# The output projection of one block and the first stage of the next in one program

**Trace summary.** How to read it: one execution, slowest core, us unless ns; L and a number is a source line. 1 busy time by engine, 2 the same in 40 slices (tenths; PEclk the granted TensorE clock), 3 DMA queues, 4 the chain that set the end, 5 groups by cost and what they waited for, 6 DMA issues and landing times. The chain is left out here.

```text
span 1224.2 us, 17230 instructions; the slowest of 8 cores (1209.8 to 1224.2 us)
## 1 busy us (share of the span) xinstructions
PE 1077.1 (88%) x6947; PEld 938.4 (77%) x6947; DVE 663.0 (54%) x1230; ACT 392.2 (32%) x729; POOL 220.8 (18%) x346
## 2 busy tenths in 40 slices
PE   3799999999999488987889968799998599989987
PEld 2378998789979377775768858398888468989987
DVE  3644223365317399987464462599969751124421
ACT  3343233325337367778142230300000243011101
POOL 1000000000015399200060000028882000000000
PEclk9899999999999699999589989899999788999999
DMA  9664322323210100000270048033047100758754
GB/s 291 209 167 143 104 77 80 103 85 97 74 55 1 33 1 1 1 1 1 78 235 1 1 123 294 1 144 132 1 156 262 65 1 1 256 180 296 278 197 152
DMA packets 23070, 133.95 MB, mean 109 GB/s; under 512 B 3952, under 2 KB 4800, under 8 KB 17104
## 3 DMA queue, kind: packets, MB, share of 16 engines
q1 hardware_dynamic: 21008, 128.54, 31.5%
q10 hardware_dynamic: 1760, 4.31, 1.2%
q0 software_dynamic: 224, 0.01, 0.1%
HBM read 131.80 MB, written 0.52 MB: 108 GB/s over the span
## 5 line engine op out<-in xcount | busy, mean ns | idle before, releaser
L549 DVE TENSOR_TENSOR w_in_low<-w_in_ring,w_in_high 128x1024 fp32r<-128x1024 f32 (+2 forms) x52 | 61.3, 1186 | 157.6 <-ACT w_in_high L438 157.4
L359 PE MATMUL ps<-w_in_high,h_split 128*128 128x256 f32 x672 | 146.1, 285 | 0.0
L359 PEld LDWEIGHTS ps<-w_in_high,h_split 128*128 128x128 f32 x672 | 114.3, 194 | 0.1
L1631 PE MATMUL ps<-own_h_T,weight_ring 128*128 128x130 f32 (+1 forms) x704 | 88.2, 288 | 1.2 <-DVEq L2213 1.2
L1631 PEld LDWEIGHTS ps<-own_h_T,weight_ring 128*128 128x128 f32 x704 | 87.1, 193 | 2.3 <-DVEq L2213 1.4
L438 ACT CAST w_in_high<-w_in_ring 128x1024 fp32r<-128x1024 f32 (+2 forms) x52 | 52.8, 1018 | 112.1 <-DMA w_in_ring<-in_w_in 112.1
L1631 PE MATMUL ps<-h_T,weight_ring 128*128 128x130 f32 x704 | 80.7, 278 | 3.7 <-DVE h_T L2291 3.7
L364 PE MATMUL ps<-h_split,w_in_high 128*128 128x512 f32 (+2 forms) x288 | 82.4, 394 | 1.6 <-DVE h_split L542 1.6
L1631 PEld LDWEIGHTS ps<-h_T,weight_ring 128*128 128x128 f32 x704 | 80.5, 194 | 3.9 <-DVE h_T L2291 3.9
L364 PEld LDWEIGHTS ps<-h_split,w_in_high 128*128 128x128 f32 (+2 forms) x288 | 51.9, 180 | 16.0 <-issue 1.8
L359 PE MATMUL ps<-w_in_low,h_split 128*128 128x256 f32 x224 | 64.1, 286 | 0.0
(11 more groups left out here) (425 smaller groups left out, 2334.9 us busy)
## 6 DMA issues: line engine op xcount, KB each, us to landing
weight_ring<-in_win SPq DMA_DIRECT2D x12, 2048.0 KB, 9.2
w_in_ring<-in_w_in SPq DMA_DIRECT2D x44, 512.0 KB, 5.5
weight_ring<-in_up SPq DMA_DIRECT2D x11, 2048.0 KB, 9.0
weight_ring<-in_down SPq DMA_DIRECT2D x8, 1408.0 KB, 7.3
w_mod_shift_scale<-in_w_mod SPq DMA_DIRECT2D x3, 2048.0 KB, 22.1
w_mod_gate<-in_w_mod SPq DMA_DIRECT2D x4, 1024.0 KB, 9.6
w_out<-in_w_out SPq DMA_DIRECT2D x2, 2048.0 KB, 14.6
stream<-in_x SPq DMA_DIRECT2D x1, 4096.0 KB, 32.2
```

The costliest lines, as they stand in the source:

```text
L359: mm = nc.tensor.matmul(ps[:, b + i // 2, WIDE * (i % 2):WIDE * (i % 2 + 1)], h[:, k, P * i:P * (i + 1)], w, start=start, stop=stop)
L549: nc.vector.tensor_tensor(w_tile(w_parts_in[1], v, k0, k1), w_tile(w_ring, v, k0, k1), w_tile(w_parts_in[0], v, k0, k1).bitcast(F32), ALU. ...
L1631: mm = nc.tensor.matmul(ps[:, b + j // 2, width * (j % 2):width * (j % 2 + 1)], w[:, k, P * j:P * (j + 1)], x[:, k, first:first + width], ...
```

**Starting point.**

| | before |
|---|---|
| median of 2 runs | 1223.87 us (1222.51 to 1225.24) |
| profiled execution, its own time | 1226.0 us |
| its span, slowest core (core 5) | 1224.2 us |
| spans of the eight cores | 1209.8 to 1224.2 us |
| mean granted TensorE clock, by core | 0.94 to 0.95 |
| PE busy in the span | 1077.1 us (88%) |
| DVE busy | 663.0 us (54%) |
| ACT busy | 392.2 us (32%) |
| squares of the own columns, ACT L1891 | 1.27 us |
| root of their mean, ACT L1895; reciprocal, DVE L2023 | 0.40 us; 1.15 us |
| copy of one turned tile out of PSUM, ACT L1899 or DVE L2016 | 1.01 or 1.22 us |

**Reference program.**

```python
def hybrid_layer(x, ...):
    ...
    y = jnp.concatenate([y_m, y_a, y_s], axis=-1) @ w_out
    return x + gate[:, None] * rmsnorm(y, g_post)

def rms_norm(x, g):
    xf = x.astype(jnp.float32)
    y = xf * lax.rsqrt(jnp.mean(xf * xf, axis=-1, keepdims=True) + EPS)
    return (y * g.astype(jnp.float32)).astype(x.dtype)
# second block: x = [meta_tokens, first block's output]; h = rms_norm(x, mix_norm_g); proj = h @ w_in
```

**Modification.** The two programs become one, without the barrier. Each stream tile is normed one by one as soon as it is finished, into buffers of its own that lie in places come free. The meta tile is turned after output tile 1 and tile 0 after output tile 2, between the products of the projection; tiles 1 to 6 follow after the last product, then the own and the previous rows, and then tile 7 and the sum of squares. ScalarE copies tiles 8 (meta) and 0 to 4 out of PSUM, VectorE 5 to 7. The root of each tile's mean square is taken alone, where one instruction did all nine. All loads are issued by SyncE: the weight ring starts when the last output tile has been multiplied, `chan`, `kiw` and `ffn_cols` follow its first piece, and the others follow its third, the rope tables after tile 7 has been turned. The rest of the output stage's code is moved into the functions `output_pe`, `output_act`, `output_dve`, `output_pool` and `output_sp` as it was.

```diff
-        y_parts = at("y_high", 17920, TT, KT, P, dtype=F32R), at("y_low", 31248, TT, KT, P, dtype=F32R)
+        y_high_tiles = [at(f"y_high{i}", 17920 + D * i, KT, P, dtype=F32R) for i in range(TT)]
+        y_low_tiles = at("y_low", 31248, TT, KT, P, dtype=F32R)
...
-        n_scrap = at("norm_scrap", 30208, D)
-        nss, nrt, nrs = (at(f"norm_{n}", 43456 + 16 * i, 16) for i, n in enumerate(("ss", "rt", "rs")))
+        hb_rows = at("normed_rows", 42544, D)
+        cleared, n_rec, n_hb, out_done = sem("cleared"), sem("n_rec"), sem("n_hb"), sem("out_done")
+        nss, nrt, nrs = (at(f"norm_{n}", 30208 + 16 * i, 16) for i, n in enumerate(("ss", "rt", "rs")))
...
-        hb = at("normed_rows", 39360, 2, D)
+        rows_of_tile = [at(f"normed_rows_{i}", 17920 + D * i, D)[:, :] for i in range(4)]
+        hb_late = post[:, :]
+        hb = {TT: hb_rows[:, :], 0: hb_late, 1: rows_of_tile[0], 2: hb_rows[:, :], 3: hb_late, 4: rows_of_tile[1],
+              5: rows_of_tile[2], 6: rows_of_tile[3], 7: hb_rows[:, :]}
+        HB_AFTER_TILE = {1: 1, 4: 2, 5: 3, 6: 4}
+        HB_AFTER_TURN = {2: f"T{TT}", 3: "T0", 7: "T2"}
...
-        SS_AT = 4
-        order = (["OWN", "PREV"] + [f"T{i}" for i in range(SS_AT)] + ["SS"] + [f"T{i}" for i in range(SS_AT, TT + 1)] + ["QI", "KI0", "KI1", "WI", "SQI", "SKI0", "SKI1"]
+        first_units = [(f"T{TT}", 2), ("T0", 3), ("T1", 0), ("T2", 2), ("T3", 3), ("T4", 0), ("T5", 1), ("T6", 2), ("OWN", 3),
+                       ("PREV", 0), ("T7", 1), ("SS", 2)]
+        order = (["QI", "KI0", "KI1", "WI", "SQI", "SKI0", "SKI1"]
                  + [f"DOT{h}" for h in range(NI + 1)] + ["HS"] + ["UG0", "HB0", "UA0", "HB1", "UG1", "HB2", "UA1", "HB3"]
                  + ["K00", "K01", "HB4", "K10", "HB5", "K11", "V0", "V1", "V2",
                     "SK00", "SK01", "SK10", "SK11", "Q0", "Q1", "GA0", "SQ0", "SQ1", "GA1", "GB0", "GB1", "CS",
                     "LM", "CV"])
         unit = {}
         used = [0] * 4
+        for name, s in first_units:
+            unit[name] = (s, used[s])
+            used[s] += 1
         for n, name in enumerate(order):
-            unit[name] = (n % 4, used[n % 4])
-            used[n % 4] += 1
+            unit[name] = ((n + 3) % 4, used[(n + 3) % 4])
+            used[(n + 3) % 4] += 1
...
+        def rows_to_columns(pe, name):
+            s, turn = unit[name]
+            if turn:
+                pe.wait_ge(unit_free[s], turn)
+            x = hb[int(name[1:])] if name[0] == "T" else dict(OWN=own, PREV=prev)[name][:, :]
+            for k in range(KT):
+                tr = nc.tensor.transpose(ps[:, 2 * s + k // 4, P * (k % 4):P * (k % 4 + 1)], x[:, P * k:P * (k + 1)], ident)
+            tr.then_inc(unit_full[s], 1)
+        def columns_kept(engine, copy, i):
+            filled(engine, f"T{i}")
+            src = bank(f"T{i}").rearrange("p b (k t) -> p (b k) t", t=P)
+            if i < TT:
+                copy(hT[:, :, META + P * i:META + P * (i + 1)], src).then_inc(free(f"T{i}"), 1)
+            else:
+                copy(hT[:, :, 0:META], src[:, :, P - META:P]).then_inc(free(f"T{i}"), 1)
...
+                mm.then_inc(o_full, 1)
+                if 1 <= i <= 2:
+                    pe.wait_ge(cleared, 1)
+                    pe.wait_ge(yT_free, 2 * TT)
+                    pe.wait_ge(n_hb, i)
+                    rows_to_columns(pe, f"T{TT if i == 1 else 0}")
...
+            for handle in used_up:
+                pool.sem_clear(handle)
+            pool.sem_inc(cleared, 1)
...
+            def stream_squares(i):
+                if i == TT:
+                    act.wait_ge(meta_in, 16)
+                else:
+                    act.wait_ge(f_vec, 2 * i + 3)
+                nc.scalar.activation(o_scrap[:, 0, :], stream[:, i, :], ACT.Square, accum_out=nss[:, i:i + 1]).then_inc(n_sq, 1)
+                act.wait_ge(n_sq, done.up())
+                nc.scalar.activation(nrt[:, i:i + 1], nss[:, i:i + 1], ACT.Sqrt, scale=1.0 / D, bias=eps_col).then_inc(n_rt, 1)
+            done = Count()
+            for i in range(TT):
+                if i:
+                    act.wait_ge(o_ss, i)
+                stream_squares(i - 1 if i else TT)
+                act.wait_ge(o_full, i + 1)
+                y = ps[:, 2 * (i % 2):2 * (i % 2) + 2, :]
+                if i:
+                    act.wait_ge(eo_rt, i)
+                nc.scalar.activation(o_scrap[:, 0, :].rearrange("p (b n) -> p b n", b=2), y, ACT.Square,
+                                     accum_out=oss[:, i:i + 1]).then_inc(o_ss, 1)
+                act.wait_ge(o_ss, i + 1)
+                nc.scalar.activation(ort[:, i:i + 1], oss[:, i:i + 1], ACT.Sqrt, scale=1.0 / D,
+                                     bias=eps_col).then_inc(eo_rt, 1)
+            act.wait_ge(cleared, 1)
+            for i in (TT, 0, 1, 2):
+                columns_kept(act, nc.scalar.copy, i)
+            act.wait_ge(o_ss, TT)
+            stream_squares(TT - 1)
...
+            def normed(j):
+                turn = 1 if j == TT else j + 2
+                dve.wait_ge(n_rt, turn)
+                nc.vector.reciprocal(nrs[:, j:j + 1], nrt[:, j:j + 1]).then_inc(n_rec, 1)
+                dve.wait_ge(n_rec, turn)
+                if j == TT:
+                    dve.wait_ge(gain_in, 16)
+                if j in HB_AFTER_TILE:
+                    dve.wait_ge(o_full, HB_AFTER_TILE[j])
+                if j in HB_AFTER_TURN:
+                    dve.wait_ge(cleared, 1)
+                    filled(dve, HB_AFTER_TURN[j])
+                nc.vector.scalar_tensor_tensor(hb[j], stream[:, j, :], nrs[:, j:j + 1], n_gain[:, :], ALU.mult,
+                                               ALU.mult).then_inc(n_hb, 1)
+            nc.vector.tensor_scalar(prev[:, :], stream[:, TT, :], place[:, 2 * TT:2 * TT + 1], None, ALU.mult).then_inc(own_vec, 1)
+            for i in range(TT):
+                normed(i - 1 if i else TT)
+                y = ps[:, 2 * (i % 2):2 * (i % 2) + 2, :]
+                dve.wait_ge(eo_rt, i + 1)
...
+            normed(TT - 1)
         with nc.Block() as block:
             @block.sync
             def _(sp):
-                sp.dma_start(kiw[:, :, :], a["kiw"]).then_inc(kiw_in, 16)
+                output_sp(sp)
+                sp.wait_ge(o_full, TT)
+                sp.wait_ge(cleared, 1)
                 for c, (name, j) in enumerate(parts_of):
+                    if c == 1:
+                        sp.dma_start(chan[:, :, :], a["chan"]).then_inc(chan_in, 16)
+                        sp.dma_start(kiw[:, :, :], a["kiw"]).then_inc(kiw_in, 16)
+                        sp.dma_start(ffn_cols[:, :, :], a["ffn_cols"]).then_inc(chan_in, 16)
+                    if c == SLOTS:
+                        sp.dma_start(same_row[:, :], a["same_row"]).then_inc(mask_in, 16)
+                        sp.dma_start(halo_meta, a["halo_meta"]).then_inc(mask_in, 16)
+                        sp.dma_start(tries[:, :], a["tries"]).then_inc(mask_in, 16)
+                        sp.dma_start(worth, a["worth"]).then_inc(mask_in, 16)
+                        sp.dma_start(halo_mask[:, :], a["halo_mask"]).then_inc(mask_in, 16)
+                        filled(sp, "T7")
+                        sp.dma_start(half_ones[:, :], a["half_ones"]).then_inc(mask_in, 16)
+                        sp.dma_start(rope[:, :, :], a["rope"]).then_inc(rope_in, 16)
+                        sp.dma_start(own_rope[:, :, :], a["own_rope"]).then_inc(rope_in, 16)
+                        sp.dma_start(key_mask[:, :], a["key_mask"]).then_inc(mask_in, 16)
...
-                transposed("OWN", own)
-                transposed("PREV", prev)
-                for i in range(TT + 1):
-                    if i == SS_AT:
-                        pe.wait_ge(own_sq_done, 1)
-                        sum_rows("SS", own_sq, R)
-                    pe.wait_ge(n_hb, i + 1)
-                    transposed(f"T{i}", hb[:, i % 2, :])
+                output_pe(pe)
+                pe.wait_ge(o_free, TT - 1)
+                for i in range(1, 7):
+                    if i == 5:
+                        pe.wait_ge(o_free, TT)
+                    pe.wait_ge(n_hb, i + 2)
+                    rows_to_columns(pe, f"T{i}")
+                pe.wait_ge(own_vec, 2 * TT + 1)
+                rows_to_columns(pe, "OWN")
+                rows_to_columns(pe, "PREV")
+                pe.wait_ge(n_hb, TT + 1)
+                rows_to_columns(pe, "T7")
+                pe.wait_ge(own_sq_done, 1)
+                sum_rows("SS", own_sq, R)
                 pe.wait_ge(h_own, KT)
...
+                output_pool(pool)
+                filled(pool, "T7")
...
-                act.dma_start(chan[:, :, :], a["chan"]).then_inc(chan_in, 16)
-                act.dma_start(ffn_cols[:, :, :], a["ffn_cols"]).then_inc(chan_in, 16)
-                act.dma_start(same_row[:, :], a["same_row"]).then_inc(mask_in, 16)
-                act.dma_start(halo_meta, a["halo_meta"]).then_inc(mask_in, 16)
```

(176 more changed lines are left out.)

3 lines of the change are left out of this document (removed).

**Outcome.** The kernel now needs 0.71% less time.

The changed kernel takes 1214.04 us (median of 11 runs, 1209.74 to 1231.96) against 1222.66 us of the kernel before (10 runs, 1220.99 to 1225.38). The ratio is 0.9929 with a 95% interval of 0.9912 to 0.9947: faster, by 0.7%, and within 2%. In some executions the cores of one die run at a lower clock and the whole takes longer; every ratio here, with its interval, leaves them out, while the medians count them. The profiled execution took 1213.32 us.

A forecast was written before the change was run, and what follows sets the result against it. It took the 29.9 us between last output product and QI, VectorE busiest, to set the end. Cutting this to about 19 wins 10.9; two turns at 1.06 leave 8.8, plus some tenths from the clock: 1214.5 us, range 1207 to 1222.

The forecast's parts named there:

- 10.9 us won in the stretch: Between the last output product and QI: QI starts about 19 us after that product, not 29.9, so 10.9 us won.
- The chain behind the last product: From the last output product to QI: last tile's finishing, own and previous rows' turning, squares, sum, root, reciprocal, own columns; 17.0 us.
- the 2 us for PSUM units that wait for ScalarE's copies: Before QI: 2 us added to the 17.0 us chain for PSUM units waiting for ScalarE's copies of tiles 3 and 4.
- Turns inside the output stage: In the output projection: turning the meta tile and tile 0 there costs TensorE two times 1.06 us.
- some tenths come back from a denser TensorE and its clock: Between last output product and QI: denser TensorE work and its clock, 0.83 there, win back some tenths of a us.
- The loads: Second block: loads start about 5 us earlier; some 10 MB at 285 GB/s take 35 us, own rope table lands near 751.
- The strongest way to the other side: Second block's loads: one queue moves 10 MB at some 200 GB/s, rope tables land ten us later, index scores wait; 1229 us.
- Later stages shift as a whole: Stages after QI: they keep their order and should shift as a whole; no size of their own given.

**Why the prediction was right, and where one step missed.**

**The main cause.** The gain is that eight of nine norms, and the turning of the tiles, no longer stand between the last output product and the first product of the second block with weights (QI, the index queries): that stretch fell from 30.8 to 17.8 us (medians of eight cores). With the norms, and the turns of the first two tiles, put back behind the last output tile it was 29.7 us on every core, though the loads came as early as in the changed kernel and there was no barrier. That kernel took 1223.37 us (ratio to the kernel before 0.9969, interval 0.9928 to 1.0011); the interval reaches into that of the changed kernel, so it is the stretch that shows the cause, not the whole time.

**The time.** Forecast were 1214.5 us and a gain of about 9; measured were 1214.04 us and 8.6 (0.9929, interval 0.9912 to 0.9947). The direction, the place and the size are right. That the number comes so close is in part luck: the sum had 10.9 us won in the stretch, 2.1 lost to turns inside the output stage and some tenths won by the clock; the runs show 13.0 won, 1.8 lost, and 2.7 lost by the clock, 8.5 together.

**The chain behind the last product: forecast 17.0 plus 2, measured 17.4.** The prediction added the chain of the own rows from single durations. In the trace of the changed kernel it runs almost link by link, 17.4 us on core 5. The term that was mis-sized is the 2 us for PSUM units that wait for ScalarE's copies. No wait of this chain was for them: TensorE's idle 0.46 us before it turned the own rows ended with VectorE's last picking of the previous rows, and ScalarE's copy of tile 4 was done at 715.9, just before the previous rows were turned into its place at 716.02. So the stretch won 12.6 us on core 5 and 13.0 in the median, instead of 10.9.

**Turns inside the output stage: forecast 2.1, measured 1.8.** From one tile's first product to the next it took 11.1 us before; the changed kernel has 11.9, 12.0 and 11.2 us at and behind the two turns, on all eight cores.

**The step that missed: "some tenths come back from a denser TensorE and its clock".** The opposite happened. On core 5 the granted clock fell to 0.50, 1.2 GHz, at 724.9, in the idle time of 4.23 us ahead of QI, and stayed there over QI's first 6.1 us; on the eight cores 3.4 to 6.1 us of QI lay in such a stretch, and QI took 9.9 instead of 7.2 us (medians). With 28 throwaway products in the gap the clock stayed at 1.00 and QI took 7.2 us on all cores. The change didn't lengthen the idle time, it changed what follows it. The kernel before was idle for 4.43 us at nearly the same point, while VectorE made the own columns, but then TensorE turned the last tiles, and the low stretch fell on these: the first eight of them took 1.97 us where eight at full clock took 1.06. In the changed kernel all turns and the sum of squares are done by then, so QI itself comes right behind the gap. The kernel with the norms put back shows that it is this order and not the early norms: it keeps the order, its gap was 4.2 us, and its QI took 9.6 us. The prediction read the mean clock of the whole stretch, 0.83, as a loss that denser work would reduce, and did not ask over which instructions it lay. The Trainium skill, page "TensorE: Matmul & The Clock Gate", section "What's actually happening", says that the reduced clock is the default state and activity releases it, with two levels of 1.2 and 2.4 GHz. The trace agrees around this stretch: only 0.50 and 1.00 were granted there, and filling the gap took the fall away.

**The loads.** The prediction had them start about 5 us earlier; counted from the last product it was 7.1 us on core 5. They took as long as forecast, 35.3 us from the first issue to the own rope table's landing at 743.6, where 35 were forecast. The last product ended 4.0 us earlier there than in the profile before, so this is 747.6 in the old count, 3.4 us better than the forecast 751. The 758.1 us that the prediction took for the moment of first use was the table's landing: VectorE had waited 15.24 us for it. It waited 16.82 us in the changed kernel, and neither wait shows in the stage that follows (24.7 us from KI0, the product behind QI, to the index scores before, 24.5 after). What the prediction overlooked is that the early issue is a condition of the gain. With the loads held back by some 7 us, to the point after the last product at which they came before, the 88 KB of `ffn_cols`, which the own columns need, landed 5.05 us after VectorE was ready (core 4), QI came 4.0 us later (median), and the kernel took 1220.69 us. With only the queue and the order of the loads changed, on the kernel before, the stretch was 30.9 us and the time 1224.74 us (ratio 0.9989, interval 0.9963 to 1.0014): nothing.

**The strongest way to the other side, one queue at 200 GB/s and rope tables that come late,** did not occur. On core 5, from the first load of the second block to the own rope table's landing, 307 GB/s were moved with one queue in the changed kernel, and 305 with two queues in the kernel before. The Trainium skill, page "DMA: Bandwidth & Descriptors", section "Issuing engines are not separate DMA queues", says that loads from any engine end up on the same 16 DMA engines and interleave. The trace agrees as far as it goes, by these two rates.

**Later stages shift as a whole: right.** From the index scores to the last down product it took 440.7 us before and 441.7 after, with some 5 us between the cores of one execution.

What stays open: how the gain of the stretch divides between the norms, the turns and the missing barrier. The own rows were turned 7.2 us after the last product behind the barrier and 6.9 without it, so there the barrier itself held up little; but it also kept TensorE from turning tiles in those 7 us. The kernel with late norms had no barrier and needed 29.7 us, against 30.8, and as it also turns the own rows behind six tiles, the 1.1 us are no clean price of the barrier. Early norms behind a barrier were not tried.

**What to carry to other kernels.**

Where one stage hands over to the next, write down the chain from the last product to the next one link by link, and ask of every instruction on those engines whether the chain needs it: what it doesn't need goes under the products, and once it is gone the next latest arrival (here a load of 88 KB with 0.3 to 4.6 us to spare) sets the start. A transfer at the head of a chain of waits counts by the idle time that it ended (here 0.86 us), not by its length (14.06 us). A mean clock over a stretch is not enough: look at which instructions run in the low part, and when work is reordered, at what now stands right behind an idle gap; a few throwaway products in the gap gave back 2.7 us here.

**What the runs showed of the hardware.**

- The low stretch of TensorE's clock began late in an idle gap or just behind it and ran on over the work that followed. In the changed kernel, after a gap of 4.23 us, it began between 1.4 us before QI and 0.6 us after QI's start and lay over 3.4 to 6.1 us of QI, in which the engine made no pause. With a gap of 9.2 us (loads held back, core 4) it began 5.8 us before QI. With 28 throwaway products in the gap 1.00 was granted throughout.
- Eight cores with dense fp32 products were granted 1.00 from at most 4.3 us after the first product of the output projection to its end (on core 5 of the kernel before, TensorE was busy in all of the 79.2 us from 633.0 to 712.2). Elsewhere a third value appeared once: in the profiled execution with the norms put back, cores 0 and 1 were granted 0.81 from 1172 us to 1218 us, near their end.
- A load of 88 KB, issued within 2 us of the first piece of 2 MB, took 8.7 to 13.0 us from issue to landing on the eight cores with one queue, and 9.5 to 14.1 on ScalarE's queue in the kernel before.
